# x rows times decayed keys: three fp32r products of high and low parts in place of one fp32 product

## What was changed

The plain fp32 product becomes three fp32r products. ScalarE makes the high parts of `ke` and of the x rows, VectorE the low part of `ke`, GpSimd the low part of the x rows, and TensorE waits for both low parts. The ten small loads of gate weights and biases are issued by ScalarE's queue and not by GpSimd's, and the dynamic DMA scratch is set to 1024 bytes.

```diff
--- before
+++ after
@@ -385,10 +385,12 @@
         sh_lo = sb("sh_lo", [P, KC, W_AB], F32R)
         v_w, = overlaid(nc, [("a_v_w", [P, 2, 2, KC * UNIT], F32R)])
         acc = sb("acc", [P, 2, KC, GK])
+        xm_low, = overlaid(nc, [("a_xm_low", [P, 2, D_MODEL], F32R)])
         xm = sb("xm", [P, 2, D_MODEL])
         tri = sb("tri", [P, 2, 2, P])
         ex = sb("ex", [P, GH, DK])
-        ke = sb("ke", [P, GH, DK])
+        ke_high = sb("ke_high", [P, GH, DK], F32R)
+        ke_low = sb("ke_low", [P, GH, DK], F32R)
         side_k = sb("side_k", [P, TURNS, GK])
         side_gates = sb("side_gates", [P, 2, GK])
         bias = sb("bias", [P, W_AB])
@@ -423,6 +425,7 @@
         run = sb("run", [P, 2, GK])
         ke_run = sb("ke_run", [P, GK])
         masks = sb("masks", [P, NT, 4])
+        xm_high = sb("xm_high", [P, 2, D_MODEL], F32R)
         ke_acc = soft[:, :, :, :].rearrange("p h r d -> p (h r d)")[:, GK:2 * GK]
         gains = diag[:, :].rearrange("p (n d) -> p n d", n=2)
         p_mo = ps("p_mo", 3 * 512)
@@ -601,6 +604,14 @@
                     act.dma_start(dst, src).then_inc(s.const, 16)
                 for n, src in enumerate((g.q_gain, g.k_gain)):
                     act.dma_start(gains[:, n, :], src.to_broadcast([P, HD])).then_inc(s.const, 16)
+                act.wait_ge(s.wg_zero, 1)
+                for c in range(3):
+                    for r in range(2):
+                        act.dma_start(wg[c * L2 + r * LR:c * L2 + (r + 1) * LR, :, r, :], g.w_gk2[0, r].rearrange("l (h d) -> l h d", h=GH)).then_inc(s.wg, 16)
+                for c in range(2):
+                    for r in range(2):
+                        row = 3 * L2 + 2 * c + r
+                        act.dma_start(wg[row:row + 1, :, r, :], g.b_gk2[:, r, :].rearrange("l (h d) -> l h d", h=GH)).then_inc(s.wg, 16)
                 act.wait_ge(s.cond, 32)
                 act.activation(g.cond_silu[:, :, :], g.cond_silu[:, :, :], ACT.Silu).then_inc(s.c_silu, 1)
                 act.wait_ge(s.c_silu, 1)
@@ -703,7 +714,9 @@
                         n = nth_outside(q)
                         act.wait_ge(s.ke0, n)
                         need(act, s.m_done, n - 1)
-                        act.activation(flat(ke[:, :, :]), flat(ex[:, :, :]), ACT.Copy, scale=rs[:, SEQ[q]:SEQ[q] + 1]).then_inc(s.ke, 1)
+                        act.activation(flat(ke_high[:, :, :]), flat(ex[:, :, :]), ACT.Copy, scale=rs[:, SEQ[q]:SEQ[q] + 1]).then_inc(s.ke, 1)
+                        act.wait_ge(s.xm[n % 2], 16 * ((n + 1) // 2))
+                        act.activation(xm_high[:, n % 2], xm[:, n % 2], ACT.Copy).then_inc(s.xm_hi, 1)
                     if (q := at(1, anyone)) is not None:
 
                         slot = x[:, q % X_SLOTS]
@@ -732,7 +745,7 @@
                     if (q := at(4, is_outside)) is not None:
                         n = nth_outside(q)
                         act.wait_ge(s.cum, n)
-                        need(act, s.ke, n - 1)
+                        need(act, s.ke_lo, n - 1)
                         need(act, s.ke_sum, n - 1)
                         act.activation(flat(ex[:, :, :]), p_e, ACT.Exp, scale=1.0 / 16).then_inc(s.ex, 1)
                     if u == LAST_B:
@@ -889,6 +902,11 @@
                         if 4 < n <= 4 + N_CTX:
                             dve.wait_ge(s.k_new[n - 5], 16)
                         dve.tensor_tensor(rot[:, (n - 1) % 2], km1[:, :, :], km2[:, :, :], ALU.add).then_inc(s.rot, 1)
+                    if (q := at(5, is_outside)) is not None:
+                        n = nth_outside(q)
+                        dve.wait_ge(s.ke, n)
+                        need(dve, s.m_done, n - 1)
+                        dve.scalar_tensor_tensor(flat(ke_low[:, :, :]), flat(ex[:, :, :]), rs[:, SEQ[q]:SEQ[q] + 1], flat(ke_high[:, :, :]).bitcast(F32), ALU.mult, ALU.subtract).then_inc(s.ke_lo, 1)
                     if (q := at(3)) is not None:
                         n = nth(q) - 1
                         values = kvl[:, n % 2, KVH * HD:KV].rearrange("p (g d) -> p g d", g=KVH)
@@ -966,14 +984,6 @@
             def _(pool):
 
                 pool.memset(wg[:, :, :, :], 0.0).then_inc(s.wg_zero, 1)
-                pool.wait_ge(s.wg_zero, 1)
-                for c in range(3):
-                    for r in range(2):
-                        pool.dma_start(wg[c * L2 + r * LR:c * L2 + (r + 1) * LR, :, r, :], g.w_gk2[0, r].rearrange("l (h d) -> l h d", h=GH)).then_inc(s.wg, 16)
-                for c in range(2):
-                    for r in range(2):
-                        row = 3 * L2 + 2 * c + r
-                        pool.dma_start(wg[row:row + 1, :, r, :], g.b_gk2[:, r, :].rearrange("l (h d) -> l h d", h=GH)).then_inc(s.wg, 16)
 
                 def step(u, at):
                     if (q := at(1)) is not None:
@@ -1002,6 +1012,10 @@
                         need(pool, s.km2, n)
                         for a in range(2):
                             pool.tensor_tensor(cs[:, a], g.gain[:, a, AH:AH + KVH, :], bc(rope[:, n % 2, a, :], 1, KVH), ALU.mult).then_inc(s.cs, 1)
+                    if (q := at(5, is_outside)) is not None:
+                        n = nth_outside(q)
+                        pool.wait_ge(s.xm_hi, n)
+                        pool.tensor_tensor(xm_low[:, n % 2], xm[:, n % 2], xm_high[:, n % 2].bitcast(F32), ALU.subtract).then_inc(s.xm_lo, 1)
                     if (q := at(0)) is not None:
                         t = SEQ[q]
                         pool.wait_ge(s.ms, nth(q))
@@ -1063,14 +1077,18 @@
                     if (q := at(6, is_outside)) is not None:
 
                         n = nth_outside(q)
-                        pe.wait_ge(s.ke, n)
-                        pe.wait_ge(s.xm[n % 2], 16 * ((n + 1) // 2))
+                        pe.wait_ge(s.ke_lo, n)
+                        pe.wait_ge(s.xm_lo, n)
                         need(pe, s.m_out, (n - 1) // 2)
                         if n == 1:
                             pe.wait_ge(s.v_out, BIAS_AT)
                             pe.wait_ge(s.rstd, BIAS_AT)
                         for k in range(KC):
-                            last = pe.matmul(summed(k), xm[:, n % 2, k * P:(k + 1) * P], flat(ke[:, :, :]), start=n % 2 == 1 and k % 2 == 0, stop=n % 2 == 0, skip_group_check=True)
+                            cols = slice(k * P, (k + 1) * P)
+                            x_high_of, x_low_of = xm_high[:, n % 2, cols], xm_low[:, n % 2, cols]
+                            pe.matmul(summed(k), x_high_of, flat(ke_high[:, :, :]), start=n % 2 == 1 and k % 2 == 0, stop=False, skip_group_check=True)
+                            pe.matmul(summed(k), x_high_of, flat(ke_low[:, :, :]), start=False, stop=False, skip_group_check=True)
+                            last = pe.matmul(summed(k), x_low_of, flat(ke_high[:, :, :]), start=False, stop=n % 2 == 0, skip_group_check=True)
                         last.then_inc(s.m_done, 1)
                     if (q := at(5)) is not None:
                         n = nth(q)
@@ -2153,7 +2171,7 @@
     s.l3h, s.lrT, s.lr_tr, s.ms, s.ones, s.proj_a, s.proj_b, s.proj_v, s.rot, s.rs, s.rstd, s.spread = new("l3h lrT lr_tr ms ones proj_a proj_b proj_v rot rs rstd spread")
     s.ssq, s.v_high, s.v_low, s.v_out, s.wg, s.wg3, s.wg_hi, s.wg_lo, s.wg_zero, s.xn = new("ssq v_high v_low v_out wg wg3 wg_hi wg_lo wg_zero xn")
     s.run, s.run_zero, s.fin, s.fin_hi, s.fin_lo, s.fin_mm, s.fin_shift, s.ke0, s.ke_sum, s.ke_total = new("run run_zero fin fin_hi fin_lo fin_mm fin_shift ke0 ke_sum ke_total")
-    s.m_done, s.m_out, s.ranks, s.sums, s.xb = new("m_done m_out ranks sums xb")
+    s.m_done, s.m_out, s.ranks, s.sums, s.xb, s.xm_hi, s.xm_lo, s.ke_lo = new("m_done m_out ranks sums xb xm_hi xm_lo ke_lo")
     s.tail_out, = new("tail_out")
     s.tail_in, s.k_new, s.v_new, s.xs, s.xm, s.tri = new("tail_in0 tail_in1"), new("k_new0 k_new1"), new("v_new0 v_new1"), new("xs0 xs1"), new("xm0 xm1"), new("tri0 tri1")
     s.x, s.rope, s.k_kept, s.v_kept = new(" ".join(f"x_in{n}" for n in range(X_SLOTS))), new("rope0 rope1"), new("k_kept0 k_kept1"), new("v_kept0 v_kept1")
@@ -2198,7 +2216,7 @@
 
 
 def build_program():
-    nc = bass.Bass("TRN2", target_bir_lowering=False)
+    nc = bass.Bass("TRN2", target_bir_lowering=False, dynamic_dma_scratch_size=1024)
     i = {name: nc.dram_tensor(name, shape, U32 if name == "c_bits" else F32, kind="ExternalInput").ap() for name, shape in inputs_of_a_core().items()}
     o = {name: nc.dram_tensor(name, shape, F32, kind="ExternalOutput").ap() for name, shape in OUTPUTS.items()}
     g = Names()
```

## What the kernel has to compute

```python
h = modulate(rms_norm(x, n1), sh1, sc1)
qg, kg, vg, og, lr, qa, ka, va = jnp.split(h @ w_in, offs, axis=-1)
gk = jnp.einsum('btrl,rlk->btrk', lr.reshape(B, T, 2, GLA_LOWRANK), w_gk2) + b_gk2
gk = (jax.nn.log_sigmoid(gk.astype(F32)) / GLA_GATE_NORM).reshape(B, T, 2, GLA_HEADS, GLA_DK)
...
def gla_chunked(q, k, v, g, s0):
    ...
    k_e = k * jnp.exp(b_last - b)
    u = jnp.einsum('bnjhd,bnjhv->bnhdv', k_e, v)
    decay = jnp.exp(b_last[:, :, 0])
    ...  # s = decay * s + u, chunk by chunk
```

## Where the time went without the edit

| what | value |
|---|---|
| time, median of 3 runs | 1041.39 us (1029.19 to 1046.62) |
| profiled execution, span of the slowest core (7) | 1039.4 us |
| span of core 0 in the same execution | 1024.3 us |
| mean granted TensorE clock, core 7 / core 0 | 0.849 / 0.876 |
| 210 to 250 us, core 7: busy PE, DVE, ACT, POOL; clock | 37.48, 31.69, 17.25, 17.90 us; 0.81 |
| 210 to 250 us, core 0: busy PE, DVE, ACT, POOL; clock | 35.30, 30.76, 18.99, 20.55 us; 1.00 |

### Its profile

How to read it: one execution, slowest core, us unless ns; L and a number is a source line. 1 busy time by engine, 2 the same in 40 slices (tenths; PEclk the granted TensorE clock), 3 DMA queues, 4 the chain that set the end, 5 groups by cost and what they waited for, 6 DMA issues and landing times. The chain is left out here.

```text
span 1039.4 us, 15608 instructions; the slowest of 8 cores (1018.1 to 1039.4 us)
## 1 busy us (share of the span) xinstructions
PE 825.6 (79%) x5052; PEld 727.5 (70%) x5052; DVE 509.7 (49%) x837; ACT 436.9 (42%) x692; POOL 260.2 (25%) x219
## 2 busy tenths in 40 slices
PE   2658999999988637767776458999487999998995
PEld 1457898888877635556665235777386999998995
DVE  2663466777765721253434535564354445443443
ACT  3656554434433423441223124778434444442331
POOL 2023354443321003320333303889400000000000
PEclk9969988888899756687898657999786999999997
DMA  8962587555544243141132283000051344442541
GB/s 257 325 188 53 128 219 188 155 157 129 101 122 108 82 120 128 50 154 41 41 122 83 76 255 130 1 1 1 14 160 76 127 168 172 174 160 89 166 164 46
DMA packets 44750, 128.07 MB, mean 123 GB/s; under 512 B 6176, under 2 KB 27264, under 8 KB 36096
## 3 DMA queue, kind: packets, MB, share of 16 engines
q1 hardware_dynamic: 43632, 126.84, 40.2%
q10 hardware_dynamic: 720, 0.14, 0.1%
q0 software_dynamic: 320, 0.10, 0.0%
HBM read 117.11 MB, written 9.96 MB: 122 GB/s over the span
## 5 line engine op out<-in xcount | busy, mean ns | idle before, releaser
L239 DVE TENSOR_TENSOR w_lo<-stage,w_hi 128x2048 fp32r<-128x2048 f32 (+1 forms) x44 | 90.0, 2049 | 73.9 <-ACT w_hi L233 73.9
L233 ACT ACTIVATE w_hi<-stage 128x2048 fp32r<-128x2048 f32 (+1 forms) x44 | 75.6, 1724 | 108.6 <-PE f_p L82 108.6
L80 PE MATMUL f_p<-f_h_hi,w_hi 128*128 128x288 f32 x352 | 105.7, 300 | 3.8 <-DVE f_h_lo L2010 3.4
L81 PE MATMUL f_p<-f_h_lo,w_hi 128*128 128x288 f32 x352 | 105.3, 299 | 0.0
L82 PE MATMUL f_p<-f_h_hi,w_lo 128*128 128x288 f32 x352 | 105.2, 299 | 0.0
L1692 POOL TENSOR_TENSOR t_tlo<-t_prob,t_thi 128x1024 fp32r<-128x1024 f32 (+1 forms) x38 | 87.3, 2312 | 68.8 <-ACT t_thi L1722 68.8
L2042 POOL TENSOR_TENSOR f_rs<-f_ms,neg_half 128x1 f32<-128x1 f32 (+1 forms) x6 | 3.2, 547 | 286.8 <-DVE f_ms L1987 286.8
L80 PEld LDWEIGHTS f_p<-f_h_hi,w_hi 128*128 128x128 f32 x352 | 67.4, 191 | 5.8 <-issue 5.8
L81 PEld LDWEIGHTS f_p<-f_h_lo,w_hi 128*128 128x128 f32 x352 | 67.6, 192 | 0.0
L82 PEld LDWEIGHTS f_p<-f_h_hi,w_lo 128*128 128x128 f32 x352 | 67.6, 192 | 0.0
L1737 DVE TENSOR_REDUCE t_mx<-t_pm 128x1 f32<-128x512 f32 x64 | 42.8, 688 | 35.6 <-PE t_pm L1802 34.8
(11 more groups left out here) (386 smaller groups left out, 2463.7 us busy)
## 6 DMA issues: line engine op xcount, KB each, us to landing
stage<-up_units SPq DMA_DIRECT2D x22, 1024.0 KB, 4.9
stage<-ada_units SPq DMA_DIRECT2D x13, 1024.0 KB, 5.3
stage<-down_units SPq DMA_DIRECT2D x16, 704.0 KB, 4.3
a_xs<-x_rows SPq DMA_DIRECT2D x18, 512.0 KB, 4.9
a_x<-x_tiles SPq DMA_DIRECT2D x18, 512.0 KB, 5.3
a_xm<-x_rows SPq DMA_DIRECT2D x14, 512.0 KB, 6.2
first_units<-ada_units SPq DMA_DIRECT2D x6, 1024.0 KB, 23.4
stage<-in_units SPq DMA_DIRECT2D x5, 1024.0 KB, 7.1
```

What stands on the lines that cost most here:

```text
L80: pe.matmul(out, ah, bh, start=first, stop=False, skip_group_check=skip)
L81: pe.matmul(out, ah, bl, start=False, stop=False, skip_group_check=skip)
L233: act.activation(ring_at(g, u, g.w_hi), staged(g, u), ACT.Copy).then_inc(g.s.w_hi, 1)
L239: dve.tensor_tensor(ring_at(g, u, g.w_lo), staged(g, u), ring_at(g, u, g.w_hi).bitcast(F32), ALU.subtract).then_inc(g.s.w_lo, 1)
```

## Measured

The kernel now needs 2.3% more time.

The changed kernel takes 1063.01 us (median of 4 runs, 1059.28 to 1066.2), the kernel before 1043.24 us (median of 4, 1029.19 to 1046.62). The ratio is 1.023, 95% interval [1.0156, 1.0304]: slower, though the interval doesn't settle whether by over 2%, and above the range that was forecast.

A forecast was written before the change was run, and what follows sets the result against it. TensorE was taken as busiest in the outside-tile loop; its chain grew from 12.3 to 12.9-13.0 us, so 0.3 to 1.0 us a tile, 4 to 13 us, pulled to +4 us by lower-clock cores: 1045 us, range 1029 to 1060 us.

The forecast's parts named there:

- the range that was forecast: Whole kernel: 1029 to 1060 us around 1045 us; slower by over 2% given 0.12.
- the direction: Whole kernel: slightly slower, 1045 us, a sum of +4 us; within 2% given 0.84.
- the wait: Tile loop products: GpSimd's 2.27 us subtraction ends near 225.7 us, 1.1 us after the products could start.
- 0.6 us of TensorE's saving: Fourteen outside tiles: TensorE gains about 0.6 us a tile, some 8 us, if it never waits.
- 0.3 to 1.0 us a tile for everything: Fourteen outside tiles: total added time per tile, 4 to 13 us in all.
- Its sum along TensorE's loop: Products to rope gains: 11.2 us, less 0.6, plus 2.3 and a hand-over, 12.9 to 13.0 against 12.3 us.
- VectorE's delay: Tile loop: VectorE estimated to be delayed while GpSimd runs; its running sum took 1.93 us beside a GpSimd multiply.
- the saving on TensorE: Tile loop products: 24 fp32r matmuls take at most 2.96 us against 3.53 us for the old ones.
- Cores at a lower clock: Tile loop there: longer period and larger TensorE saving, so it may come out even.
- the sum was pulled down for it: Whole kernel: possible break-even on lower-clock cores pulls the sum, from 4 to 13 us, to +4 us.
- the gate weights cost nothing: ScalarE's queue at the start: the gate weights delay it before the first weights have landed, costing nothing.

The follow-up runs named there:

- the last two experiments: Changed kernel without GpSimd's subtraction for the low part of x: 1038.64 us; changed kernel without either low part: 1033.69 us.

## Review

### Why the prediction was wrong

**The main cause.** GpSimd's subtraction for the low part of the x rows, 2.4 us a tile, costs the loop over the outside tiles twice. It makes TensorE wait 1.6 to 1.8 us a tile at the products, and while it runs it holds a tiny operation of VectorE for 1.86 us that took 0.17 us before. The loop, from TensorE's first product of x rows and keys to the last sum of the banks, took 162.9 us before and 193.6 us after (median of the eight cores). With the wait taken away and the subtraction kept it took 183.1 us, with the subtraction gone too 171.2 us, and without VectorE's own low part as well 163.8 us. Taken away in this order, 22 of the 31 us are the subtraction's, 7 us VectorE's new operation, and 1 us is left for the three products and ScalarE's copies. The times of the whole kernel went the same way: 1063.0, 1053.9, 1038.6 and 1033.7 us.

The measured loss is 20 us by the medians (1043.2 to 1063.0), and 37 us against the kernel before in executions in which every core had the high clock (1026 us, timed later, beside the last two experiments). Of these 37 us, some 7 remain between 1026 and 1033.7 us, and little of that is in the loop of a core at full clock. In the profiled execution without either low part the six cores at full clock in the loop have spans with a median of 1023.0 us (the six of the kernel before 1021.3), and the two slowest cores are those at a clock of 0.84 there.

**Right: the direction and the wait.** The forecast said that the products would wait for the subtraction, as it comes last in GpSimd's chain behind the key rotation, and that 0.6 us of TensorE's saving would be overrun by it. The wait was put at 1.1 us after the old start, with 2.3 us for the subtraction; the traces show waits of 1.6 to 1.8 us and 2.39 us.

**Wrong, and most of the miss: what happens to VectorE.** The forecast took TensorE for the engine that sets the loop, since it was busy longest, and allowed 0.3 to 1.0 us a tile for everything. Its sum along TensorE's loop gives 0.6 to 0.7 us; nothing in it leads down to 0.3, and VectorE's delay was named but given no term of its own. Measured were 2.7 us a tile in the first four pairs of tiles of a core at full clock (30.6 us a pair and not 25.3), and 31 us over the fourteen tiles. A pair runs from one of VectorE's sums of the banks to the next. TensorE is on the path for a third of it (7.9 of 25.3 us before, from its gate product to the gate ranks that VectorE copies a step later); from that copy to the next sum VectorE works with hardly a gap, and this part grew from 8.69 to 10.98 us. Two rows account for it: the held operation, 1.86 - 0.17 = 1.69 us, and the new one, 0.6 us to the start of the next. Removing TensorE's wait left that part at 10.99 us; removing the subtraction brought it to 9.34 us.

Such holds were there to be read in the kernel before. VectorE's running sum of the keys took 1.93 to 2.08 us on core 0 whenever it began while GpSimd multiplied 128x1024 elements, until 0.3 us after that multiply's end, and at most 0.49 us when GpSimd was idle; a subtraction for the values took 0.54 to 0.56 us beside GpSimd's rope gains and 0.28 us alone. One row of the running sum, GpSimd idle, and two of the subtraction, alone and beside GpSimd:

```profile
291.83 0.48 DVE L842 SCALAR_TENSOR_TENSOR a_ke_run<-a_ke_run,a_masks,a_ex 128x256 f32<-128x256 f32 x1
```
```profile
142.41 0.28 DVE L896 TENSOR_TENSOR a_vst<-a_kvl,a_vst 128x128 fp32r<-128x128 f32 x1
222.53 0.55 DVE L896 TENSOR_TENSOR a_vst<-a_kvl,a_vst 128x128 fp32r<-128x128 f32 x1
```

The Trainium skill, page GPSIMD Engine Reference, section "Key points", says that GpSimd shares its SBUF interfaces with VectorE and contends with VectorE instructions that have two SBUF inputs or run in a two-port performance mode. The traces agree for two SBUF inputs, with the rows above, and with the key normalisation, which took 1.10 us and not 0.28 where GpSimd's subtraction for the x rows ran earlier and overlapped it. The scaling that was held 1.7 us has one SBUF input; whether it ran in a two-port performance mode no trace shows.

**Wrong: the saving on TensorE.** The forecast priced the three products at most at 2.96 us against 3.53 us for the fp32 ones. That holds at full clock: 2.90 us were measured. But after idle time ahead of them, the wait for the exponential and then for the low part, the granted clock fell from 1.00 to 0.50, that is from 2.4 to 1.2 GHz, and they took 4.40 us. The wait for the low part isn't the only idle time that comes before such a fall: with it taken away the products still took 4.2 to 5.2 us in six of thirteen tiles of core 0, and without either low part the same products took 2.90 us on a core that kept the clock and 4.42 us on one that lost it. The Trainium skill, page TensorE: Matmul & The Clock Gate, section "What's actually happening", calls the lower clock the default that activity releases; the traces fit that.

**A theory that fell.** It was held that the low clock was the second half of the loss. Twelve matmuls whose result nothing uses, put in the wait, brought the mean clock in the loop from 0.89 to 0.95 and made the products short again in most tiles, yet the kernel took 1063.9 us against 1063.0, and the loop 189.9 against 193.6 us. In the step looked at, the products were done 1.75 us before VectorE came to the sum of the banks. The clock is worth little here while VectorE's chain is as long as TensorE's.

**Half right: cores at a lower clock.** It was expected that TensorE's saving would be larger there, that they might come out even, and the sum was pulled down for it. Cores 6 and 7 at the lower clock before took 177.3 and 175.6 us for the loop, and cores 2 and 3 of the changed kernel, at 0.79 and 0.80 there, 197.3 and 197.2 us. They lost some 20 us, less than the 31 us of a core at full clock, but far from even.

**The gate weights, and the smaller DMA scratch.** The forecast said that the gate weights cost nothing, and nothing shows against it. Their ten loads kept ScalarE from its first function until 12.57 us instead of 5.3 us, but it took up the first weights at 14.68 us, when they had landed (17.09 us before). The first projection of core 0 began at 66.0 us against 65.2 before, and at 64.0 to 65.6 us in the five other kernels with the same loads. Neither they nor the scratch were put back alone; the kernel without either low part has both, and its loop is within 1 us of before.

**Not foreseen: ScalarE's copy waits for the x rows.** Before, only TensorE needed them, at the products; now ScalarE's copy needs them a step earlier, and its later work waits behind it. On core 0 TensorE's last wait for ScalarE's exponential before the first products grew from 0.94 to 4.85 us, most of the 5.1 us by which the loop starts later there; without either low part it was 3.38 us, and there ScalarE waited 5 to 6 us in all for these loads on each of three cores. The row before, then two rows after:

```profile
161.29 0.35 PE L1062 MATMUL a_p_g<-a_wg_side,a_lrT 100*128 100x256 f32 x1 [0.94 <-ACT a_ex L737]
```
```profile
160.46 1.06 ACT L719 ACTIVATE a_xm_high<-a_xm 128x1024 fp32r<-128x1024 f32 x1 [2.22 <-DMA a_xm<-x_rows]
166.47 0.55 PE L1076 MATMUL a_p_g<-a_wg_side,a_lrT 100*128 100x256 f32 x1 [4.85 <-ACT a_ex L750]
```

What stays open: what the copy, 1.05 us a tile, and its wait cost by themselves, as no kernel without them was timed; why the clock falls on one core and not on another after nearly the same waits; and why the slowest cores of the kernel without low parts have a lower clock than those of the kernel before at its fastest.

### What to carry to other kernels

In a pipelined loop the busiest engine isn't yet the one that sets the period: follow the chain through one whole period, stretch by stretch, and ask which engine is in it in each. An operation given to an engine with idle time is paid for at its place in that engine's order, and by the neighbour that it holds up while it runs; the trace before can show such holds, as an operation with two durations. A saving on TensorE that turns into idle time ahead of the next products can be lost through the clock.

### What the runs showed of the hardware

- A VectorE operation on 128x2 elements was held for 1.69 us beside a GpSimd subtraction of 128x1024 (0.17 to 1.86 us, median of the trace), to within 0.05 us of that subtraction's end, while its reduction before it (0.27 us) and a 128x1 scaling (0.14 us) at the start of the same subtraction were not.
- A VectorE operation with two SBUF inputs of 128x256 elements took 1.93 us when it began beside a GpSimd multiply of 128x1024 (1.99 us) and 0.48 us when GpSimd was idle, in one and the same trace.
- After two waits close together in a step (0.84 us for the exponential, then 1.6 us for the low part) TensorE fell to a granted clock of 0.50 at the products; with the second wait filled with matmuls the mean clock of the loop was 0.95, not 0.89, and with the second wait taken away it was still 0.89. After nearly the same waits (1.82 and 1.91 us) it fell on one core and not on another.
- On core 0, 24 fp32r matmuls of 256 columns took 2.90 us at full clock, 8 fp32 ones of the same shape (16 rows in the trace) 3.53 us.
